# Layer 0's feed-forward in two parts: a pass for the 256 context tokens, then the 1024 latents through the seven-product phase of layer 1

**Profiler page.** The page is one execution under the profiler, slowest core; times in us unless marked ns, Lnnn a source line. Parts: engine busy times, 40 slices in busy tenths (PEclk is TensorE's granted clock), DMA queues, the critical chain, the costliest instruction groups (busy, mean ns, idle before and its releaser), DMA issues. The chain is left out here.

```text
span 3392.5 us, 49081 instructions
## 1 busy us (share of the span) xinstructions
PE 3165.7 (93%) x17736; PEld 2538.3 (75%) x17736; DVE 2125.9 (63%) x3278; ACT 1336.4 (39%) x2083; POOL 1124.9 (33%) x1155
## 2 busy tenths in 40 slices
PE   6989799999999999999998899899999699999996
PEld 3876577777788888888886676677777588888884
DVE  4653578876644444444447763578875767777677
ACT  3432567664422221111112442567663333333332
POOL 1433455552110000000001333355551465555663
PEclk9999899999999999999999899899999899999998
DMA  6548411104221111111105466311113111111113
GB/s 240 189 169 289 152 40 32 48 26 171 106 62 37 37 37 37 37 37 37 37 31 189 145 221 243 111 43 48 48 70 135 62 53 53 55 44 55 53 53 118
DMA packets 191971, 309.61 MB, mean 91 GB/s; under 512 B 15462, under 2 KB 141934, under 8 KB 180550
## 3 DMA queue, kind: packets, MB, share of 16 engines
q1 hardware_dynamic: 189701, 306.76, 27.0%
q10 hardware_dynamic: 2113, 0.77, 0.1%
HBM read 244.02 MB, written 63.47 MB: 91 GB/s over the span
## 5 line engine op out<-in xcount | busy, mean ns | idle before, releaser
L133 PE MATMUL banks<-h_hT,up_u_hi 128*128 128x512 f32 (+1 forms) x1056 | 375.0, 355 | 7.1 <-DVE up_u_lo L2048 5.7
L134 PE MATMUL banks<-h_hT,up_u_lo 128*128 128x512 f32 (+1 forms) x1056 | 374.5, 355 | 0.0
L135 PE MATMUL banks<-h_hT,up_u_hi 128*128 128x512 f32 (+1 forms) x1056 | 374.3, 354 | 0.0
L133 PE MATMUL banks<-ff_d_lo,ff_a_hi 128*128 128x512 f32 x792 | 316.4, 399 | 25.5 <-DVE h_acc L3215 12.5
L135 PE MATMUL banks<-ff_d_hi,ff_a_hi 128*128 128x512 f32 x792 | 309.1, 390 | 0.0
L134 PE MATMUL banks<-ff_d_hi,ff_a_lo 128*128 128x512 f32 x792 | 308.9, 390 | 0.0
L2480 POOL TENSOR_TENSOR ff_ms<-ff_ss,c_eps 128x1 f32<-128x1 f32 x10 | 11.1, 1114 | 894.6 <-ACT ff_t_gate L2591 894.6
L2631 DVE TENSOR_TENSOR ff_acc<-banks,ff_acc 128x512 f32<-128x512 f32 x220 | 150.8, 689 | 175.2 <-PE banks L135 175.0
L1603 PE MATMUL banks<-c_ident,al_prA 128*128 128x128 f32 x1312 | 215.0, 278 | 19.8 <-ACT al_oTC L1906 18.4
L3215 DVE TENSOR_TENSOR h_acc<-banks,h_acc 128x512 f32<-128x512 f32 x336 | 224.9, 689 | 4.1 <-PE banks L135 0.9
L133 PEld LDWEIGHTS banks<-h_hT,up_u_hi 128*128 128x128 f32 x1056 | 200.2, 190 | 36.1 <-issue 5.9
(11 more groups left out here) (372 smaller groups left out, 8044.0 us busy)
## 6 DMA issues: line engine op xcount, KB each, us to landing
kv_m_wm<-in_w_mod_dram SPq DMA_DIRECT2D x40, 1024.0 KB, 6.5
up_u_raw<-in_w_up_dram SPq DMA_DIRECT2D x44, 512.0 KB, 3.8
ff_d_raw<-in_w_down_dram SPq DMA_DIRECT2D x44, 512.0 KB, 3.3
hT_d<-fr_hs SPq DMA_DIRECT2D x20, 1024.0 KB, 4.9
st_hs<-hT_d SPq DMA_DIRECT2D x20, 1024.0 KB, 8.0
q_d<-fr_qs SPq DMA_DIRECT2D x18, 512.0 KB, 2.6
al_quA<-q_d SPq DMA_DIRECT2D x18, 512.0 KB, 4.1
al_quB<-q_d SPq DMA_DIRECT2D x36, 256.0 KB, 5.2
```

Of the source, the lines that this page charges most:

```text
L133: e.matmul(out, w[0], x[1], start=start, stop=False)
L134: e.matmul(out, w[1], x[0], start=False, stop=False)
L135: return e.matmul(out, w[0], x[0], start=False, stop=stop)
```

**Old kernel.**

| | before |
|---|---|
| time, median of 3 | 3396.14 us (3395.6 to 3397.0) |
| the profiled execution: its time, its span | 3394.43 us, 3392.5 us |
| TensorE, busy share of the span | 93% |
| VectorE, ScalarE, GpSimd, busy share | 63%, 39%, 33% |
| layer 0, 1000 to 1800 us: TensorE busy in 100 us, granted clock | 99.2 to 99.6 us, 1.00 |
| layer 1, first product of halves to last up-projection matmul | 2671.0 to 3353.2 us |
| layer 1, last store issued | 3387.9 us |
| layer 1, 2671 to 2712 us: TensorE busy, granted clock | 28.0 of 41 us, 0.77 to 0.80 |
| VectorE, a 128x1024 low part: in layer 0 (GpSimd idle), in layer 1 (GpSimd at work) | 1.22 us, 2.18 us |
| VectorE, one tap of 128x255 | 0.48 us |
| ScalarE, a 128x1024 high part | 1.04 us |

**Reference program.**

```python
def dwconv(h, w, b):                      # CONV_W = 3 taps along the tokens, one filter a channel
    ...
def conv_ffn(h, w_up, w_conv, b_conv, w_down):
    z = dwconv(h @ w_up, w_conv, b_conv)  # (tokens, 1024) @ (1024, 2 * 2816)
    g, val = jnp.split(z, 2, axis=-1)
    return (jax.nn.silu(g) * val) @ w_down
...
for l in range(DEPTH):                    # DEPTH = 2
    last = l == DEPTH - 1
    ...
    fx = conv_ffn(modulate(rms_norm(x, g_pre_ffn[l]), mx[3], mx[4]), w_up[l], w_conv[l], b_conv[l], w_down[l])
    x = x + mx[5] * rms_norm(fx, g_post_ffn[l])
    if not last:
        fc = conv_ffn(modulate(rms_norm(xc, g_pre_ffn[l]), mc[3], mc[4]), w_up[l], w_conv[l], b_conv[l], w_down[l])
        xc = xc + mc[5] * rms_norm(fc, g_post_ffn[l])
```

**Change tried.** Layer 0's `ffn_phase` is taken out. In its place a `ContextPass` makes the feed-forward of the two context tiles, 22 steps of 48 matmuls of 256 columns and 12 of 512, with its down-projection added up in four banks of PSUM over all steps. Its first step is made at the end of `mix_out_phase`. Then the 1024 latents go through `ffn_halves_phase`, so that each weight of layer 0's feed-forward is loaded and split twice. While the context pass runs, the sums and splits of five of the latents' seven operands are made beside it, one small piece a step. The context's norm, residual and stores are made in the latents' first step. The context's up-weights have one buffer from step 1 on (step 0 has its own), its down-weights two. Of the residual stream, the two tiles that layer 1's projection begins with stay in SBUF.

```diff
-U_AT = 161696
+X_AT = 57248
+X_SLOT = 16384
+DC_AT = 73632
+UC_AT = (81824, 198560)
+TC_AT = 223136
...
+class ContextPass:
...
+        self.u_raw, self.u_hi, self.u_lo = ([at(f"{m}{v}", [P, 2, KD, P], UC_AT[v] + i * size, dt) for v in range(2)]
+                                            for i, (m, dt) in enumerate((("u_raw", F32), ("u_hi", F32R), ("u_lo", F32R))))
...
+        self.z = [[banks.all[:, 512 * (2 * v + s):512 * (2 * v + s) + CTX_LEN] for s in range(2)] for v in range(2)]
+        self.acc = [banks.all[:, 2048 + D * t:2048 + D * (t + 1)] for t in range(CT)]
...
+    def load_up(self, e, f, s):
+        if f >= 2:
+            e.wait_ge(self.u_lo_done, 2 * (f - 1) + s + 1)
+        e.dma_start(self.u_raw[min(f, 1)][:, s], self.up_v[:, :, s, f * P:(f + 1) * P]).then_inc(self.u_in[s], 16)
+
+    def load_down(self, e, f):
+        if f == 1:
+            e.wait_ge(self.u_lo_done, 2)
+        if f >= 2:
+            e.wait_ge(self.dn_done, f - 1)
+        e.dma_start(self.d_raw[f % 2][:, :], self.w_down[f * P:(f + 1) * P, :]).then_inc(self.d_in[f % 2], 16)
+
+    def split_hi(self, e, f, s):
+        v = min(f, 1)
+        e.wait_ge(self.u_in[s], 16 * (f + 1))
+        if f >= 2:
+            e.wait_ge(self.up_done, 2 * (f - 1) + s + 1)
+        e.copy(self.u_hi[v][:, s], self.u_raw[v][:, s]).then_inc(self.u_hi_done, 1)
+
+    def split_lo(self, e, f, s):
+        v = min(f, 1)
+        e.wait_ge(self.u_hi_done, 2 * f + s + 1)
+        e.tensor_tensor(self.u_lo[v][:, s], self.u_raw[v][:, s], self.u_hi[v][:, s], ALU.subtract).then_inc(self.u_lo_done, 1)
+
+    def up(self, e, f, s):
+        v = min(f, 1)
+        e.wait_ge(self.u_lo_done, 2 * f + s + 1)
+        if f >= 2:
+            e.wait_ge(self.conv, 4 * (f - 2) + 2 * s + 2)
+        for k in range(KD):
+            ins = product(e, self.z[f % 2][s], (self.u_hi[v][:, s, k, :], self.u_lo[v][:, s, k, :]),
+                          (self.h[:, 0, k, :], self.h[:, 1, k, :]), k == 0, k == KD - 1)
+        ins.then_inc(self.up_done, 1)
+
...
+    def down(self, e, f):
+        e.wait_ge(self.d_lo_done, f + 1)
+        e.wait_ge(self.a_lo_done, f + 1)
+        v = f % 2
+        for t in range(CT):
+            a = self.a_hi[:, v, t * P:(t + 1) * P], self.a_lo[:, v, t * P:(t + 1) * P]
+            for cols in (slice(0, 512), slice(512, D)):
+                w = self.d_hi[v][:, cols], self.d_lo[v][:, cols]
+                ins = product_onto(e, self.acc[t][:, cols], a, w, f == NF - 1, f == 0)
+        ins.then_inc(self.dn_done, 1)
+
...
+                if i == 2 and cx is not None:
+                    for s in range(2):
+                        cx.load_up(e, 0, s)
+                    cx.load_down(e, 0)
...
-                            up.gate_chunk(e, z_gate, hT, 0, range(KD // 2))
...
-                            up.gate_chunk(e, z_gate, hT, 0, range(KD // 2, KD))
-            if hv is None:
-                e.wait_ge(lo_done, 2 * (2 * FIRST // P))
-                up.gate_chunk(e, z_gate, hT, FIRST, range(KD))
+                if i == N and cx is not None:
+                    e.wait_ge(lo_done, 2 * CT)
+                    e.wait_ge(ys_lo, 2 * N)
+                    for s in range(2):
+                        cx.up(e, 0, s)
...
-def ffn_phase(nc, l, c, t0, inp, mod_d, hT, up_first, xs_d, out_of, nxt, banks):
...
-            up(0, 2)
-            with e.Fori(0, NF // 2 - 1) as q:
-                up(q * 2 + 1)
-                up(q * 2 + 2)
-                down(q)
-            up_last(NF - 1)
-            down(NF // 2 - 1, True)
...
+            def context_loads():
+                cx.load_down(e, 1)
+                for f in range(2, NF):
+                    for s in range(2):
+                        cx.load_up(e, f, s)
+                    cx.load_down(e, f)
+                    if f == 4:
+                        hv.load_w1g(e, 0)
+                        hv.load_w1v(e, 0)
+                        hv.load_w2g(e, 0)
+                        hv.load_w2v(e, 0)
+                e.wait_ge(cx.up_done, 2 * NF)
+                e.dma_start(cG, mod_d[l].rearrange("v (m f) -> m v f", f=D)[GATE_FFN][CTXV].partition_broadcast(P)).then_inc(c_gate_in, 16)
+                e.dma_start(cg, inp["g_post_ffn"][l].partition_broadcast(P)).then_inc(c_gate_in, 16)
+                for t in range(CT):
+                    e.dma_start(cx_res[t], xs_d[t]).then_inc(c_x_in[t], 16)
+
+            def context_stores():
+                for t in range(CT):
+                    e.wait_ge(c_added, t + 1)
+                    e.dma_start(out_of(t), cx_res[t]).then_inc(nxt.x_stored, 16)
+
...
+                done = stored if nxt is None else nxt.kept[t] if t < 2 else nxt.x_stored
+                e.dma_start(out_of(t + CT), acc[:, slots[t], :]).then_inc(done, 16)
+                if t == 3 and nxt is not None:
+                    nxt.load_w(e, 2)
+            if nxt is None:
+                e.wait_ge(stored, 16 * N)
...
+            def context():
+                for f in range(NF):
+                    if f:
+                        cx.down_lo(e, f)
+                    if f < cx.N_SUMS:
+                        cx.operand_sum(e, hv, f)
+                    if f == NF - 4:
+                        hv.sum_first(e, 0, False)
+                    if f >= NF - 3:
+                        hv.split_lo(e, 0, f - (NF - 3))
+
...
                     e.wait_ge(moved, j * 2 - 1)
+                elif cx is not None:
+                    e.wait_ge(cx.conv, 4 * (NF - 2) + 4)
+                    e.wait_ge(cx.x_lo, cx.N_OPERANDS)
                 up(j, 0, ze[:, :])
+                if starts(j) and cx is not None:
+                    cx.down(e, NF - 1)
...
+            if cx is not None:
+                for f in range(1, NF):
+                    for s in range(2):
+                        cx.up(e, f, s)
+                    cx.down(e, f - 1)
...
+            def context_square(t):
+                e.wait_ge(cx.dn_done, NF)
+                if t:
+                    e.wait_ge(c_sq, t)
+                e.activation(cx.junk[:, :], cx.acc[t], ACT.Square, scale=D ** -0.5, accum_out=css[:, t:t + 1]).then_inc(c_sq, 1)
+
+            def context():
+                for f in range(NF):
+                    more = 0 < f < NF - 1
+                    cx.middle(e, f, 0)
+                    if more:
+                        cx.split_hi(e, f + 1, 0)
+                    cx.middle(e, f, 1)
+                    cx.silu(e, f)
+                    if more:
+                        cx.split_hi(e, f + 1, 1)
+                    if f:
+                        cx.down_hi(e, f)
+                    cx.gated_hi(e, f)
+                    if 0 <= f - 1 < cx.N_OPERANDS:
+                        cx.operand_hi(e, hv, f - 1)
+                    if f >= NF - 3:
+                        hv.split_hi(e, 0, f - (NF - 3), False)
+
             def step(j):
-                if starts(j):
+                if starts(j) and cx is not None:
+                    for k in range(K):
+                        operand_hi(6, k)
+                    move_extra(j)
+                    hv.split_hi(e, j, 3)
+                    for t in range(CT):
+                        context_square(t)
+                    move_one(j)
+                    hv.split_hi(e, j, 4)
+                    for k in range(K):
+                        operand_hi(5, k)
+                    hv.split_hi(e, j, 5)
...
+            def context_scale(t):
+                e.wait_ge(c_gate, 1)
+                e.wait_ge(c_pow, 2 * t + 2)
+                e.scalar_tensor_tensor(out=cx.acc[t], in0=cx.acc[t], scalar=crs[:, t:t + 1], in1=cG, op0=ALU.mult, op1=ALU.mult).then_inc(c_scaled, 1)
+
+            def context_add(t):
+                e.wait_ge(c_scaled, t + 1)
+                e.wait_ge(c_x_in[t], 16)
+                e.tensor_tensor(cx_res[t], cx.acc[t], cx_res[t], ALU.add).then_inc(c_added, 1)
+
+            def context():
+                cx.split_lo(e, 1, 1)
+                for f in range(NF):
+                    more = 0 < f < NF - 1
+                    cx.taps(e, f, 0)
+                    if more:
+                        cx.split_lo(e, f + 1, 0)
+                    cx.taps(e, f, 1)
+                    cx.gate(e, f)
+                    if more:
+                        cx.split_lo(e, f + 1, 1)
+                    cx.gated_lo(e, f)
+                    if 0 <= f - 1 < cx.N_OPERANDS:
+                        cx.operand_lo(e, hv, f - 1)
+
...
+                if starts(j) and cx is not None:
+                    for k in range(K):
+                        operand_lo(6, k)
+                    for k in range(K):
+                        operand5(k)
+                    context_scale(0)
+                    context_scale(1)
+                    for k in range(K):
+                        operand_lo(5, k)
+                    gate_a(j)
...
             with Phase(nc, f"h{l}") as outer:
+                hv = Halves(nc, loads, outer, l, inp)
```

(115 more changed lines are left out.)

466 lines of the change are left out of this document (145 added, 321 removed).

**Outcome.** The edit saved 1.1% of the run time.

The changed kernel takes 3357.76 us (median of 4, 3356.91 to 3361.28) against 3395.87 us of the kernel before in the same comparison: 38.1 us less, a ratio of 0.9893 with a 95% interval of 0.9881 to 0.9904. The profiled execution took 3361.28 us, with a span of 3359.5 us; it is the slowest of the four.

The account below looks back on a forecast made before the run. TensorE, busy over 99% at full clock in layer 0's feed-forward, was taken as the bound, so matmul count sets the time. 61 - 17 - 7 - 8 - 3 + 3 = 29 us, plus a little for idle stretches: 3396 - 33 = 3363 us, range 3340 to 3390.

Parts of the forecast that it names:

- The work: Layer 0's feed-forward: fewer matmuls cut a step from 41.5 to 38.7 us, 61 us less in 22 steps.
- What layer 0 lost before: Layer 0's old feed-forward: two idle stretches of 6 us for first weights' splits, for which a little gain was added.
- The context step: Context pass: late single-buffered up-weight loads and stretched splits make a step 9.3 us, not 8.5; 17 us lost.
- VectorE slowed by GpSimd: Context pass: GpSimd working beside VectorE stretches a split of 1.04 or 1.22 us towards 2.2 us.
- The first latent step: Start of layer 0's latents: 8 us lost, against 13 of 41 us at layer 1's start.
- The norm of the context: Start of the latents: stands in the way although operands are made ahead; part of the 8 us lost.
- The tail: Layer 0, last up matmul to last store: idle time grows from 17 to 24 us, 7 us lost.
- The start: End of the mixing phase: matmuls no longer hidden there cost 3 us more.
- Two tiles kept in SBUF: Start of layer 1: the two tiles kept in SBUF give back 3 us.
- The way to the slower side: Context pass: chained loads and splits hold steps at 11.5 us, costing 66 us, 3412 us total; slower given 0.07.

**Why the prediction was right, and which of its terms were off.**

The forecast was 3363 us with a range of 3340 to 3390 us, and the kernel took 3357.76 us, 38 us less than before where 33 had been forecast. The main cause is the number of matmuls. The feed-forward of layer 0 kept TensorE busy over 99% of the time at full clock, and the change takes 264 of its matmuls of 512 columns away by making the up-projection of the latents from seven products of halves where eight would be wanted. At 0.2285 us each this is 60.3 us. With these 264 put back by themselves, as a redundant eighth product in every latent step, the kernel took 3414.27 us, 56.5 us more, and each latent step grew from 30.2 to 32.9 us, the full price of 12 matmuls. So there is hardly any slack behind TensorE, although VectorE, ScalarE and GpSimd had 224, 165 and 474 us more work than before.

Point by point:

- **The work, forecast 61 us less.** Measured 60.3 us by the counts of the two traces. This step held.
- **What layer 0 lost before, forecast 4 us.** The forecast counted its old feed-forward as work alone and added 4 us for two idle stretches of 6 us that the splits of the first weights had cost. The trace of the kernel before shows one such stretch, TensorE waiting 5.7 us for the first low part of the up-weights, and without it the first product came 5.4 us earlier (924.9 against 930.3 us). From that product to the last up product it shows 12.0 us more than the work, most of it about 1 us in every second step (TensorE waits 3.5 us in ten waits for VectorE to add up a down-projection). So 17 us fell away where 4 had been counted.
- **The context step, forecast 9.3 us instead of the 8.5 us of its matmuls, 17 us lost.** Measured 9.0 us in the mean and 10.4 us lost. The mechanism was in part the forecast one: the up-weights have one buffer, and the first of their two loads goes out behind a load that waits for a down-projection, to land after 5.0 us in the median, where the forecast took the median of the kernel before, 3.8 us, as the least. But the loss is not even: 4.7 us of it lie in the one step whose up-weights were queued behind four loads for the latents, which the forecast did not consider. With the two up-weight loads issued ahead of the down-weights' load the context pass took 192.9 us instead of 199.3 and the kernel 3349.96 us instead of 3357.76. The other half of the reason, VectorE slowed by GpSimd, was real as a delay but did not hold TensorE up: in that same run VectorE's low part of the gated product still took 2.63 us instead of 0.42, and TensorE's matmuls waited for no low part of the up-weights. With the low part of the down-weights made by VectorE instead of GpSimd, which also gives VectorE 1.2 us more to do in a step, the delay was gone and the kernel took 3358.39 us, no less than before that edit. The Trainium skill, DMA: Bandwidth & Descriptors, in its section on the anatomy of one DMA, says that the DMA engines do not wait on semaphores and that such a wait happens on the issuing sequencer before the dispatch. The trace agrees: wherever the buffer of the first up-weight load was already free and nothing else stood between, that load was issued 0.4 us after the waiting load of down-weights.
- **The first latent step, forecast 8 us lost.** Measured 11.6 us in that step and 5.1 us more in the last, 18.0 us in all between the first latent product and the last, so this was the most mis-sized term. The forecast took only the idle time in the first 41 us of layer 1's phase, 13 us, as what that start costs; TensorE's 93 matmuls there are 21.3 us of work, so 19.7 us were lost. It left out the matmuls made at the lower clock right after such gaps (0.81 to 0.83 in the mean of 19 us) and the whole last step, where TensorE waits 3.2 us for an accumulation and runs at 0.91; layer 1's last step in the kernel before has the same wait of 3.2 us. The norm of the context, which the forecast named as standing in the way, is a small part: without its arithmetic the stretch from the first latent product to the last low part of the down-weights was 2.9 us shorter (670.6 against 673.5 us). The rest of the first step's loss is its own chain of moves, sums and splits by the waits; no run took that chain away.
- **The tail, forecast 7 us more without matmuls.** Measured 25.1 against 18.2 us, 6.9 us. The tail as a whole became shorter, 36.1 against 45.6 us, with VectorE busy 23.8 of 24 us there and two token tiles fewer to add and scale; TensorE's saved work of 16.4 us is only partly gained.
- **The start, forecast 3 us lost because fewer matmuls are hidden at the end of the mixing phase.** Measured 4.6 us at the change of phase, between the context's first products and 935.25 us: 3.1 us of waiting and 1.1 us of matmuls that turn the hidden state. The start of the first product moved by up to 2.5 us from kernel to kernel in the experiments, so a us or two here means nothing.
- **Two tiles kept in SBUF, forecast 3 us gained.** Measured nothing: layer 1's first turn started 1.5 us after the last store was issued, with the tiles reloaded (1871.4 after 1869.9 us) and with them kept (1833.6 after 1832.1 us). The reload had been issued at 1858.1 us and was over before that point.

That the total came out within 5 us was partly luck. The loss between the latents' first and last product was 10 us larger than forecast, the kept tiles brought 3 us less and the change of phase cost 1.6 us more; against that the context steps lost 6.6 us less than forecast, and the old phase's own waits, hardly counted, gave back 13 us more.

The way to the slower side, chained loads and splits that hold a context step at 11.5 us and give 3412 us in all, did not come: the step took 0.5 us more than its 8.5 us of matmuls, not 3.

**What to carry to other kernels.**

Where one engine is at its peak, count its instructions and price them at their distance in a stream: that gave 60.3 us where 61 had been forecast. Then size what is given back by all of a stretch's time less its work, not by its idle time alone, since matmuls at a lower clock look busy. In a queue that issues in program order, put a load whose buffer is free ahead of one that must wait, and look for loads of the next phase that stand ahead of one that is urgent: a change of order alone brought another 6 to 8 us here.

**What the runs showed of the hardware that I had not expected.**

VectorE's low part of the gated product, 128x256 with both inputs in SBUF, takes 0.42 us alone and 2.62 us in nearly every context step of the changed kernel. The timeline of one step (start us, us):

```profile
1053.89 1.22 DVE L2092 TENSOR_TENSOR cx_u_lo<-cx_u_raw,cx_u_hi 128x1024 fp32r<-128x1024 f32 x1
...
1054.08 3.29 POOL L2146 TENSOR_TENSOR cx_d_lo<-cx_d_raw,cx_d_hi 128x1024 fp32r<-128x1024 f32 x1 [4.61 <-ACT cx_d_hi L2142]
...
1055.02 2.62 DVE L2138 TENSOR_TENSOR cx_a_lo<-cx_tz,cx_a_hi 128x256 fp32r<-128x256 f32 x1
1057.57 0.68 DVE L2183 TENSOR_TENSOR uh_x_lo<-uh_x_sum,uh_x_hi 128x512 fp32r<-128x512 f32 x1
```

It ends 0.27 us after GpSimd's operation (1057.64 against 1057.37 us), as if it had not begun before; the next VectorE operation, twice the size, then takes 0.68 us. In the steps where GpSimd follows with a second operation of 1.47 us, that next one takes 1.78 us (at 1023.28 us). The other side pays too: GpSimd's operation takes 3.29 us here, begun 0.19 us after VectorE's 128x1024 low part, and 2.41 us at the end of the pass (at 1124.91 us), where no such operation of VectorE runs ahead of it. With the operation moved off GpSimd the median of VectorE's fell to 0.42 us. The forecast took contention as a stretching of VectorE's work; in these rows it is a wait for one long operation of GpSimd, paid by the `tensor_tensor` that comes behind it. The Trainium skill, SBUF — State Buffer, in its section on who interferes with whom, says that the port pair which VectorE and GpSimd share is an exclusive lock and that a VectorE instruction with two inputs in SBUF contends with a GpSimd instruction that reads SBUF; the trace agrees, with 2.62 us against 0.42 us.

In the tail of layer 0 the mean granted clock was 0.76 (1798 to 1822 us) where it had been 1.00 in the kernel before (1840 to 1864 us), with VectorE setting the pace and TensorE busy 16.7 and 17.9 of the 24 us, in gaps. Nothing shows that it cost time there.
